# A two-phase MLP on one core: weight sums from GpSimd to VectorE, squares from VectorE to ScalarE, feature operands later, raw weight slots cut by row tiles

## The edit

The DVE does all eight weight sums of a block (`weight_sum`), one right behind a unit's split, at `UP_MIX_POS` and `DOWN_MIX_POS`; POOL does none. Relu and square of the four features are two ACT instructions each (`feature`); DVE keeps only the addition. The operands are handled from the fifth unit (position 4) on, and S1 to S4 stand at positions 6, 7, 10, 11. `c11` has two buffers. A raw slot is now a set of row tiles over all columns (4 tiles by 512 columns in up, 2 by 1024 in down), so a slot holds both column halves of one unit's rows: `a` needs one slot, `b` two. Slot loads wait for the splits of units 8, 9, 10, 11 in up, and 8, 9, 12, 13 in down. Stores of P6 and P7 stand between the loads. In the last up block the first sides are asked for before the operands' stores, and block 16 stores C12, P6, P7 and P3 behind its own first loads. The semaphore `lam_loaded` is merged into `if_loaded`. In block 0 the first sums of inputs (`low_sums(0)`) stand behind all four additions to `xs`.

```diff
-OPERANDS_Q7 = ("P1", "P4", "P2", "C12", "P5", "P6", "P7", "P3")
-OPERAND_POS = {"P1": 0, "P4": 1, "P2": 2, "C12": 3, "P5": 4, "P6": 5, "P7": 6, "P3": 8}
+OPERANDS_Q7 = ("P1", "P4", "P2", "P5", "C12", "P6", "P7", "P3")
+OPERAND_POS = {"P1": 4, "P4": 4, "P2": 5, "P5": 8, "C12": 9, "P6": 10, "P7": 11, "P3": 12}
+SUM_POS = {"S1": 6, "S2": 7, "S3": 10, "S4": 11}
+UP_MIX_POS = {0: "a0", 1: "b0", 2: "a1", 3: "b1", 5: "c0", 6: "c1", 8: "d0", 9: "d1"}
+DOWN_MIX_POS = {0: "a0", 1: "b0", 2: "a1", 3: "b1", 4: "c0", 5: "c1", 7: "d0", 8: "d1"}
...
-    UP_SLOT = {"P1": 0, "P2": 1, "P7": 0, "P5": 2, "P4": 3}
-    DOWN_SLOT = {"P1": 0, "P2": 2, "P7": 1, "P5": 0, "P4": 2, "P3": 3}
+    def tiles(part, down):
+        return part.rearrange("p (k n) -> p k n", k=2 if down else 4)
+    def piece_of(slot, half, down):
+        n = BLK if down else 256
+        return tiles(flat[slot][:], down)[:, :, n * half:n * (half + 1)]
...
         def load_up(slot, b, ready, count):
-            k, f = slot % 2, slot // 2
-            column = (b.first // 2) * 1024 + f * 512 + (b.first % 2) * 256
-            src = w_up_v[:, 8 * k:8 * k + 8, ds(b.turn * (b.per * 512) + column, 256)]
+            src = w_up_v[:, 4 * slot:4 * slot + 4, ds(b.turn * (b.per * BLK) + b.first * BLK, BLK)]
             sp.wait_ge(ready, count)
-            sp.dma_start(flat[slot][:].rearrange("p (k n) -> p k n", k=8), src).then_inc(raw_loaded[slot], 16)
-        w_down_g = w_down[0].rearrange("(q k p) n -> p q k n", p=P, k=8)
+            sp.dma_start(tiles(flat[slot][:], False), src).then_inc(raw_loaded[slot], 16)
...
-        def loads_after_up(b, load):
-            load(0, b.next(), unit_lo, b.of(UNITS, 8))
-            load(1, b.next(), mix_w_ready, b.of(8, 8))
-        def later_loads_after_up(b, load):
-            load(2, b.next(), unit_lo, b.of(UNITS, 10))
-            load(3, b.next(), unit_lo, b.of(UNITS, 12))
+        def load_next(slot, b, load):
+            load(slot, b.next(), unit_lo, b.of(UNITS, 9 + slot))
...
         def up_block(b):
             before = None if isinstance(b.turn, int) and b.of(1) == 0 else b.next(-1)
             if before:
-                for name in operand_list(before)[:-1]:
+                for name in ("P1", "P4", "P2", "P5"):
                     store_operand(before, name)
-            loads_after_up(b, load_up)
+            load_next(0, b, load_up)
+            load_next(1, b, load_up)
+            if before:
+                store_operand(before, "P6")
+            load_next(2, b, load_up)
+            if before:
+                store_operand(before, "P7")
+            load_next(3, b, load_up)
             if before:
                 store_operand(before, "P3")
-            later_loads_after_up(b, load_up)
-        def down_block(b):
+        def down_block(b, chunk=None):
             d = b.first - N_UP
             sides_free = d % 2 and (not isinstance(b.turn, int) or b.of(1) < N_BLOCKS - 4)
@@ -607,8 +623,10 @@
             next_side(0)
             next_side(1)
-            for slot, lo, pi in ((1, 8, 2), (0, 10, 3), (2, 12, 4), (3, 14, 5)):
+            for slot, lo, pi in ((0, 9, 2), (1, 10, 3), (2, 13, 4), (3, 14, 5)):
                 load_down(slot, b.next(), unit_lo, b.of(UNITS, lo))
+                for name in {0: ("C12",), 1: ("P6", "P7", "P3")}.get(slot, ()) if chunk else ():
+                    store_operand(chunk, name)
                 next_side(pi)
...
-        for name in operand_list(last_up):
+        for name in ("P1", "P4", "P2", "P5"):
             store_operand(last_up, name)
         load_side(1, q1, "P1")
         load_side(1, q1, "P2")
         load_side(1, q1, "P6")
-        down_block(Block_no(0, 4, N_UP))
+        down_block(Block_no(0, 4, N_UP), last_up)
...
-        def up_mixes(b):
-            for u in range(2):
-                pool.wait_ge(unit_lo, b.of(UNITS, u + 1))
-                pool.wait_ge(raw_loaded[2], b.of(16, 512 + 16))
-                mixed(nc.gpsimd.tensor_tensor(half_slot(0, u), half_slot(0, u), half_slot(2, u), ALU.subtract))
-                pool.wait_ge(raw_loaded[3], b.of(16, 512 + 16))
-                pool.wait_ge(mix_w_ready, b.of(8, 2 * u + 1))
-                mixed(nc.gpsimd.tensor_tensor(mix[u][:], half_slot(3, u), half_slot(0, u), ALU.subtract))
...
+        def feature(b, k):
+            c = (c11[b.first % 2], c22, c21, c12)[k]
+            if k < 3:
+                act.wait_ge(dve_read, b.of(3, k + 1))
+                nc.scalar.activation(c[:], c[:], ACT.Relu).then_inc(hid_ready, 1)
+            else:
+                act.wait_ge(unit_used, b.of(UNITS, UNITS))
+                if not isinstance(b.turn, int) or b.of(1):
+                    act.wait_ge(side_lo, b.of(7))
+                nc.scalar.activation(c[:], up_bank(b, "P3")[:], ACT.Relu).then_inc(hid_ready, 1)
+            act.wait_ge(hid_ready, b.of(8, 2 * k + 1))
+            nc.scalar.activation(c[:], c[:], ACT.Square).then_inc(hid_ready, 1)
...
         def operands_at(b, n):
+            if n == 0:
+                feature(b, 1)
+            if n == 3:
+                feature(b, 2)
+                feature(b, 3)
             for name in operand_list(b):
                 if OPERAND_POS[name] == n:
                     operand_hi(b, name)
...
+        def weight_sum(b, which, down):
+            kind, u = which[0], int(which[1])
+            low = 2 + u
+            first, second = piece_of(u, 0, down), piece_of(u, 1, down)
+            third, fourth = piece_of(low, 0, down), piece_of(low, 1, down)
+            t = tiles(mix[u][:], down)
+            if kind == "b":
+                dve.wait_ge(raw_loaded[low], b.of(16, 512 + 16))
+                dve.wait_ge(mix_w_ready, b.of(8, 2 * u + 1))
+            if kind == "d":
+                dve.wait_ge(mix_w_ready, b.of(8, 2 * u + 2))
+            if down:
+                out, p, q, op = {"a": (first, second, first, ALU.subtract), "b": (t, fourth, first, ALU.subtract),
+                                 "c": (second, fourth, second, ALU.subtract), "d": (third, third, t, ALU.subtract)}[kind]
+            else:
+                out, p, q, op = {"a": (first, first, second, ALU.subtract), "b": (t, fourth, first, ALU.subtract),
+                                 "c": (second, second, fourth, ALU.add), "d": (t, third, t, ALU.subtract)}[kind]
+            nc.vector.tensor_tensor(out, p, q, op).then_inc(mix_w_ready, 1)
         block0 = Block_no(0, 2, 0)
...
         def hidden(b, name):
             k = ("C11", "C22", "C21").index(name)
-            done, bank, add, c = (("P2", up_bank(b, "P2"), xc1, c11), ("P5", up_bank(b, "P5"), xv1, c22),
+            done, bank, add, c = (("P2", up_bank(b, "P2"), xc1, c11[b.first % 2]), ("P5", up_bank(b, "P5"), xv1, c22),
                                   ("P4", up_bank(b, "P4"), xc2, c21))[k]
             dve.wait_ge(unit_used, b.of(UNITS, 2 * PRODUCTS.index(done) + 2))
-            dve.wait_ge(act_read, b.of(4, (1, 3, 2)[k]))
+            dve.wait_ge(act_read, b.of(3, (1, 3, 2)[k]))
+            if not isinstance(b.turn, int) or b.of(1) > (k == 0):
+                dve.wait_ge(side_lo, operands_until(b, 2 if k == 0 else 1))
             nc.vector.tensor_tensor(c[:], bank[:], add[:], ALU.add).then_inc(dve_read, 1)
-            dve.wait_ge(dve_read, b.of(4, k + 1))
-            nc.vector.scalar_tensor_tensor(out=c[:], in0=c[:], scalar=0.0, in1=c[:], op0=ALU.max, op1=ALU.mult).then_inc(hid_ready, 1)
-        def hidden_last(b):
...
                 if not first or n >= RING:
                     unit_split_lo(b, n, False)
+                    if n in UP_MIX_POS:
+                        weight_sum(b, UP_MIX_POS[n], False)
```

203 lines of the change are left out of this document (85 added, 118 removed).

## The computation

```python
# one decoder layer, SEQ 512, D_MODEL 2048, D_FF 8192, float32
...                                   # attention, mLSTM, merge, cross-attention: x after them
hf = rms_norm(x, norm_mlp[l])
x = x + jnp.square(jax.nn.relu(hf @ w_up[l])) @ w_down[l]
return rms_norm(x, norm_final)
```

## The kernel as it stood

| | before |
|---|---|
| median of 3 runs | 2992.3 us (2990.12 to 2993.88) |
| the profiled execution | 2992.04 us, span 2989.9 us |
| PE busy | 2808.7 us, 94% |
| DVE busy | 1949.2 us, 65% |
| ACT busy | 1089.0 us, 36% |
| POOL busy | 776.9 us, 26% |
| mean granted TensorE clock | 0.976 |

### One profiled run, no edit

The page is one execution under the profiler, slowest core; times in us unless marked ns, Lnnn a source line. Parts: engine busy times, 40 slices in busy tenths (PEclk is TensorE's granted clock), DMA queues, the critical chain, the costliest instruction groups (busy, mean ns, idle before and its releaser), DMA issues.

```text
span 2989.9 us, 39333 instructions
## 1 busy us (share of the span) xinstructions
PE 2808.7 (94%) x15081; PEld 2424.7 (81%) x15081; DVE 1949.2 (65%) x2057; ACT 1089.0 (36%) x1427; POOL 776.9 (26%) x382
## 2 busy tenths in 40 slices
PE   8999999999999999999978989898989799999998
PEld 7888888887888888888778989898988577777786
DVE  6222254544347466423479898989898688899995
ACT  6222243433322233223454444344444333333333
POOL 1000000000000000000035353535443555556661
PEclk9999999999999999999989999999999899999999
DMA  7322323323332234522224545353537855555533
GB/s 255 111 91 94 98 99 104 106 98 112 104 108 98 95 109 159 175 98 97 71 95 145 184 137 192 128 189 133 188 137 254 313 199 196 210 202 191 197 127 113
DMA packets 222818, 434.42 MB, mean 145 GB/s; under 512 B 10393, under 2 KB 76042, under 8 KB 212746
## 3 DMA queue, kind: packets, MB, share of 16 engines
q1 hardware_dynamic: 221290, 422.74, 40.9%
q10 hardware_dynamic: 1440, 10.49, 0.9%
HBM read 354.55 MB, written 78.64 MB: 145 GB/s over the span
## 4 chain that ended last, share of the span: by engine, by line
PE 66%; DVE 16%; issue 8%; POOL 4%; DMA 4%; ACT 2%; SPq 0%; DVEq 0%; POOLq 0%; ACTq 0%
PE acc L1914 15%; PE acc L1916 15%; PE acc L1915 15%; DVE flo L1692 7%; PE acc L2252 5%; PE acc L2254 4%; PE acc L2255 4%; DMA flat<-in_w_down 3%; DVE staged L1755 2%; POOL flat L761 2%; DVE x_half L1814 2%; DVE s L1749 1%; DVE c L1739 1%; POOL flat L766 1%; ACT fhi L1085 1%
## 5 line engine op out<-in xcount | busy, mean ns | idle before, releaser
L1692 DVE TENSOR_TENSOR flo<-flat,fhi 128x1024 fp32r<-128x1024 f32 x340 | 582.1, 1729 | 72.7 <-ACT fhi L1085 71.4
L1225 DVE TENSOR_TENSOR wlo<-raw,whi 128x2048 fp32r<-128x2048 f32 x128 | 293.2, 2291 | 490.2 <-ACT whi L796 489.1
L1085 ACT ACTIVATE fhi<-flat 128x1024 fp32r<-128x1024 f32 x340 | 357.2, 1057 | 450.9 <-PE acc L2255 162.0
L1914 PE MATMUL acc<-act_hi,whi 128*128 128x512 f32 x1088 | 432.3, 397 | 0.5 <-DVE act_lo L1229 0.5
L1916 PE MATMUL acc<-act_hi,wlo 128*128 128x512 f32 x1088 | 425.0, 391 | 0.0
L1915 PE MATMUL acc<-act_lo,whi 128*128 128x512 f32 x1088 | 424.1, 390 | 0.0
L796 ACT ACTIVATE whi<-raw 128x2048 fp32r<-128x2048 f32 x128 | 244.5, 1910 | 436.7 <-PE acc L1916 427.5
L2252 PE MATMUL acc<-x_low,fhi 128*128 128x256 f32 x512 | 161.0, 315 | 93.6 <-DVE flo L1692 93.6
L1916 PEld LDWEIGHTS acc<-act_hi,wlo 128*128 128x128 f32 x1088 | 204.2, 188 | 43.8
L1914 PEld LDWEIGHTS acc<-act_hi,whi 128*128 128x128 f32 x1088 | 204.4, 188 | 43.5 <-issue 2.4
L1915 PEld LDWEIGHTS acc<-act_lo,whi 128*128 128x128 f32 x1088 | 204.6, 188 | 39.4
(11 more groups left out here) (365 smaller groups left out, 6643.3 us busy)
## 6 DMA issues: line engine op xcount, KB each, us to landing
raw<-in_w_in SPq DMA_DIRECT2D x80, 1024.0 KB, 5.1
flat<-in_w_up SPq DMA_DIRECT2D x64, 1024.0 KB, 9.5
flat<-in_w_down SPq DMA_DIRECT2D x64, 1024.0 KB, 5.2
hid_scratch<-staged SPq DMA_DIRECT2D x114, 512.0 KB, 3.1
side_P<-hid_scratch SPq DMA_DIRECT2D x56, 1024.0 KB, 7.5
raw<-in_w_out SPq DMA_DIRECT2D x16, 1024.0 KB, 5.2
gates_scratch<-gate_out ACTq DMA_DIRECT2D x10, 1024.0 KB, 3.9
raw<-in_w_ckv SPq DMA_DIRECT2D x8, 1024.0 KB, 12.2
```

What stands on the lines that cost most here:

```text
L1085: nc.scalar.activation(fhi[ring(b, n)][:], unit_source(down, n), ACT.Copy).then_inc(unit_hi, 1)
L1225: nc.vector.tensor_tensor(wlo[n % 2][:], raw[n % 4][:], whi[n % 2][:].bitcast(F32), ALU.subtract).then_inc(lo_ready, 1)
L1692: nc.vector.tensor_tensor(flo[ring(b, n)][:], unit_source(down, n), fhi[ring(b, n)][:].bitcast(F32), ALU.subtract).then_inc(unit_lo, 1)
L1914: nc.tensor.matmul(dst, s_hi, v_hi, start=first, stop=False)
```

## On the chip

Faster: a run takes 5.8% less time than it did.

The changed kernel takes 2819.36 us (median of 4 runs, 2817.25 to 2820.04) against 2991.21 us of the kernel before, run beside it. The ratio is 0.9423, with a 95% interval from 0.9407 to 0.9439: 172 us, or 5.8%, less. The forecast was 2816 us in a range from 2799 to 2853. The profiled execution took 2817.25 us, its span is 2815.3 us.

The account below looks back on a forecast made before the run. PE stalled once per up block behind DVE instructions stretched by POOL's sums; afterwards PE should bound both phases. 2989.9 - 126.8 (up) - 9 (block 0) - 14 (transition) - 26 (later down), plus 2.1, gave 2816 us, range 2799 to 2853.

Parts of the forecast that it names:

- rival C: Both phases: weight sums are dear on DVE, at 3.25 us each the kernel is slower, 3194 us; chance 0.02.
- its break-even: Both phases: at 2.4 us per DVE sum the time does not change; chance 0.01.
- Rival B: Up blocks: the stall shrinks but stays, PE stopping at unit 4, 60 us in all, 2876 us; chance 0.09.
- The difference is POOL: Up blocks, before unit 3's split: a POOL sum makes DVE instructions with two SBUF tensors 2 to 2.2 us longer.
- Transition: Blocks 16 and 17: 10 us lost instead of 23.7, so minus 14; bounds 2 and 24 lost.
- P3's stage: Block 16: it waits for C12's store behind sides and slot loads, costing about 3 us.
- a wait of ACT for stores under 5 us: Block 16: sign that the forecast is right, ACT waiting under 5 us for stores.
- b0 of block 17: Transition: b0 waits for slot 2, costing about 3 us.
- those 14.5 MB: Transfers from P5's store in block 15 to x's second half: 36 us of full queue, ending 15 us into block 16.
- Later down: Down blocks from 2396 us to the last block: 3 us lost instead of 29, so minus 26.
- rival A: Down does not gain, staying at 29 lost, and the transition stays at 23.7: 2852 us; chance 0.15.
- the 2.4 us of slack of P1's landing: Down blocks: P1's landing ends at 8.5 us, PE needs it at 10.9, the tightest slack.

Follow-up runs that it names:

- e2_pool_sums: Changed kernel with its eight weight sums per block back on POOL, each behind its own split, slots 2 and 3 of up blocks loaded later: 2862.4 us.
- e10_dve_early: Changed kernel with operands and feature sums at early places and the order of stores this needs, sums on DVE, squares on ACT: 2825.2 us.
- e8_pool_early: Changed kernel with weight sums on POOL, squares on DVE, operands and feature sums at the old early places with their order of stores: 2896.0 us.
- e11_pool_row_early: e8_pool_early with POOL's sums of the up blocks in a row again, as in the kernel before; down untouched: 2964.7 us.
- e7_side_groups: Changed kernel with slot 3 and x's first half before sides P5 and P4, and sides for blocks 18 and 19 behind block 16's stores: 2806.2 us.
- e13_splits_twice: Changed kernel with some splits done twice on DVE, five of fourteen in up blocks and six in down blocks: 2873.5 us.
- e1_pool_beside: Changed kernel with POOL adding a private 128x512 tensor to itself 16 times a block, nothing waiting for it: 2999.9 us.

## Looking back

### Why the prediction was right, and where its reasons were not

**The price of a sum.** Taken as 1.22 us, at a pitch of 1.14; measured 1.219. All splits came down to 1.22. This was right, and it rules out rival C and its break-even.

**Up blocks.** 40.32 us forecast and measured, PE without a gap, minus 126.8 as written. DVE is busy for 516.91 of 604.8 us, 34.5 a block (34 forecast); ACT for 366.77, 24.5 a block (26 forecast). Rival B didn't show.

**The reason given for it.** Incomplete. The prediction blamed the longer instructions, each 2 us, eight times per block, on POOL, and concluded that taking POOL away frees the phase. It does. But by e2_pool_sums three quarters of the gain come without that. In the order in which I undid the parts, from the changed kernel back: sums on POOL 43 us, squares on DVE 26, early places and stores 8, POOL's sums in a row 69, and the rest 26. The parts don't add up in another order, since the squares and the early places of e10_dve_early each cost nothing a block once POOL is silent; the kernel before with nothing but its sums moved to DVE wasn't run. What the step from the earlier trace rows to "The difference is POOL" left out is when POOL runs. Six of its sums stood in a row over the stretch where PE's lead is shortest. Of the 8.4 us that PE lost per up block, the row is 4.5 (e8_pool_early against e11_pool_row_early at the start of block 16, divided by 15 blocks); most of the others go with DVE's work, 43.3 us a block in e8_pool_early, passing PE's 40.3. PE's waits for `flo` in blocks 1 to 15 say the same: 91.2 us in 15 waits of up to 6.2 before, 40.3 us in 29 waits of up to 1.4 in e8_pool_early. A forecast from this step alone would have promised little for a change that leaves the sums on POOL, and 129 us were there.

**The rest of 26 us** wasn't taken apart: slots, two buffers of `c11`, order of loads, block 0. 21 of it lie in down, which took 623.8 us before and 603.2 in e11_pool_row_early. There too the kernel before had its sums in a row and e11_pool_row_early has most of them spread, so the row may be the cause again; but the slots are other ones too, and no run parts the two.

**Block 0.** Minus 9 forecast, minus 10.4 measured; unit 4 starts at 1538.6 us, forecast 1538.

**Transition.** 10 us lost forecast, 15.3 measured: 87.2 us with 317 matmuls of 0.2267 us, 71.9 of work. 11.5 of the 15.3 us are PE's waits, and the others go with the lower clock behind them. That is inside the bounds (2 to 24), but the terms were wrong. P3's stage was put down at 3 us and held ACT for 10.4; the prediction's own sign, a wait of ACT for stores under 5 us, failed. b0 of block 17 was to cost 3 and cost PE nothing. The largest miss is a wait that had no term: slot 3, one of the transfers in those 14.5 MB, of which I asked only when x would arrive. ACT could use it 6.3 us after block 16 had begun. In e7_side_groups, where other transfers stand behind slot 3 and sides that nobody wants yet behind the stores, PE loses 3.8 of 87 us.

**The rate of the queue.** It moved 419 and 410 GB/s in the windows above, a little under the 434 of the earlier trace rows, and in e7_side_groups 398 over 87 us. The Trainium skill (SBUF — State Buffer, table of bandwidths) has about 358; the rows decide. The transition did lose 5 us more than forecast, but by the order of the transfers: e7_side_groups took the loss away with the same bytes.

**Later down.** 3 us lost forecast, none measured: 500.4 us for 2210 matmuls, all busy. With it rival A falls. DVE there is busy for 453.76 of 500.4 us, 91%, and e13_splits_twice shows why this is enough: the 2.4 us of slack of P1's landing held until DVE's sum passed PE's time.

**The rule on moving work.** The Trainium skill (Perfetto Trace Analysis, Optimizing Scalar/DVE Operations) says that moving work between GpSimd and VectorE might not help. This case disagrees in this direction, with a price: e2_pool_sums has DVE busy for 1861.9 us without the 248 sums, and the changed kernel for 1779.4 with them. At 1.14 each the sums are 283 of the latter, so 1496 are left, and POOL doing the sums cost DVE 366 us, 1.47 per sum, against 1.14 for doing it itself. e1_pool_beside, where the same engine only added numbers nobody reads, agrees with the rule's premise that the two get in each other's way.

**The sum.** 126.8 + 9 + 14 + 26 = 175.8 forecast, 174.6 measured: block 0 gave 1.4 more, later down 3 more, and the transition 5 to 6 less. That the total is so near is partly luck: the misses had both signs. One sum in the rivals was wrong, too: with the transition at 23.7 lost instead of 10, rival A adds 14 there and not 10, so it stood at 2856 us, outside the range that was to reach it.

### What to carry to other kernels

Where one engine's elementwise work makes another engine's instructions longer, ask when it runs before asking who should run it: the same eight sums in each up block cost 69 us more in a row than spread one behind each unit, and still 27 where DVE's other work stood later and the squares were on ACT. When an engine is taken off, test the other edits that protected against it: here the squares on ACT and the later places were each worth nothing a block afterwards. In a burst of transfers write down for each one when it is wanted, by whom, and with which others it is waited for, and issue them in that order.

### What was not expected of the hardware

A sum or split of DVE that starts just behind a POOL sum of 128 x 1024 gets about 2.2 us longer, whatever its own size: in e8_pool_early a square of 128 x 512 took 2.89 us (0.68 alone), in the earlier trace rows 2.86, and a split of 128 x 1024 took 3.42 instead of 1.22. Beside a POOL addition of 128 x 512 it gets 0.85 longer (S1 at 1.53 in e1_pool_beside). DVE's relu and square, which reads one tensor twice, went from 0.69 to 2.17 in e8_pool_early. It was stretched by less because it started later in POOL's sum, as these rows of POOL and then of DVE show:

```profile
1795.96 2.79 POOL L768 TENSOR_TENSOR flat<-flat 128x1024 f32<-128x1024 f32 x1 [1.16 <-DVE flo L1701]
...
1812.27 2.78 POOL L768 TENSOR_TENSOR flat<-flat,flat 128x1024 f32<-128x1024 f32 x1 [1.77 <-DVE flo L1701]
```

```profile
1813.42 2.17 DVE L1744 SCALAR_TENSOR_TENSOR c<-c 128x512 f32<-128x512 f32 x1
```

POOL's sums end at 1798.75 and 1815.05. The square that started at 1796.41 ends at 1799.30, the relu and square at 1815.59: 0.55 and 0.54 us behind POOL's end, and S1 of the earlier trace rows ends 0.54 behind that of the earlier trace rows. So the price was about what was left of POOL's sum. Landings, which read a bank and a tensor, kept their 732 to 752 ns beside POOL's additions in e1_pool_beside. An end that follows POOL's end looks like waiting for the other, not like a shared rate. The Trainium skill (SBUF — State Buffer, on the shared port pair) describes it so: the pair is locked for a whole instruction by GpSimd or by a VectorE instruction with two inputs in SBUF, and the other is blocked until it ends. These rows agree with it, landings included.
